# Expert stage of a mixture-of-experts layer: float32 transposes, with the high and low parts split off behind them

**Profiler page.** How to read it: one execution, slowest core, us unless ns; L and a number is a source line. 1 busy time by engine, 2 the same in 40 slices (tenths; PEclk the granted TensorE clock), 3 DMA queues, 4 the chain that set the end, 5 groups by cost and what they waited for, 6 DMA issues and landing times. The chain is left out here.

```text
span 4373.4 us, 68437 instructions
## 1 busy us (share of the span) xinstructions
PE 3827.3 (88%) x20294; PEld 3198.5 (73%) x20295; DVE 2177.2 (50%) x4001; ACT 1319.9 (30%) x2759; POOL 1347.6 (31%) x1278
## 2 busy tenths in 40 slices
PE   6999999999994778999939999999999999999900
PEld 4878778878783666888728788887888888888800
DVE  4655655655556853333386445525455664500056
ACT  4333333333321112222213333333333333333311
POOL 1322322322322100000034344434444444433256
PEclk9999999999996888999959999999999999999955
DMA  3000000000001013333236454535454554411188
GB/s 113 30 29 20 29 29 20 29 29 20 29 25 55 0 70 139 132 126 130 106 115 217 169 179 172 197 119 182 153 188 176 208 205 154 172 48 58 43 303 320
DMA packets 180453, 496.43 MB, mean 114 GB/s; under 512 B 15728, under 2 KB 26868, under 8 KB 179832
## 3 DMA queue, kind: packets, MB, share of 16 engines
q1 hardware_dynamic: 139160, 345.42, 23.0%
q0 software_dynamic: 22896, 83.37, 5.3%
q10 hardware_dynamic: 18288, 66.59, 3.8%
HBM read 374.22 MB, written 121.11 MB: 113 GB/s over the span
## 5 line engine op out<-in xcount | busy, mean ns | idle before, releaser
L1987 DVE CAST w_hi<-w_raw 128x2048 fp32r<-128x2048 f32 x192 | 305.2, 1590 | 721.2 <-ACTq L2070 400.5
L2146 PE MATMUL e_bank<-w_hi,e_xT_hi 128*128 x1520 | 609.2, 401 | 29.2 <-DVE w_lo L1989 27.3
L2148 PE MATMUL e_bank<-w_hi,e_xT_lo 128*128 x1520 | 603.6, 397 | 0.0
L2147 PE MATMUL e_bank<-w_lo,e_xT_hi 128*128 x1520 | 603.1, 397 | 0.0
L737 PE MATMUL a_bank<-a_w_hi,a_xT_hi 128*128 128x512 f32 (+1 forms) x1280 | 502.4, 393 | 72.7 <-DVE a_xT_lo L542 72.7
L1989 DVE TENSOR_TENSOR w_lo<-w_raw,w_hi 128x2048 fp32r<-128x2048 f32 x192 | 533.3, 2777 | 6.6
L739 PE MATMUL a_bank<-a_w_hi,a_xT_lo 128*128 128x512 f32 (+1 forms) x1280 | 487.9, 381 | 0.0
L738 PE MATMUL a_bank<-a_w_lo,a_xT_hi 128*128 128x512 f32 (+1 forms) x1280 | 485.4, 379 | 0.0
L2021 POOL TENSOR_TENSOR hh<-sg,up 128x512 f32<-128x512 f32 x95 | 133.3, 1403 | 767.0 <-ACT up L2085 389.5
L2146 PEld LDWEIGHTS e_bank<-w_hi,e_xT_hi 128*128 128x128 f32 x1520 | 287.6, 189 | 95.2 <-issue 30.4
L737 PEld LDWEIGHTS a_bank<-a_w_hi,a_xT_hi 128*128 128x128 f32 x1280 | 246.8, 193 | 132.7 <-DVE a_xT_lo L542 51.8
(11 more groups left out here) (403 smaller groups left out, 7087.9 us busy)
## 6 DMA issues: line engine op xcount, KB each, us to landing
w_raw<-in_w_gate SPq DMA_DIRECT2D x64, 1024.0 KB, 5.3
w_raw<-in_w_up SPq DMA_DIRECT2D x64, 1024.0 KB, 5.4
w_raw<-in_w_down SPq DMA_DIRECT2D x64, 1024.0 KB, 5.8
experts_dram<-ys ACTq DMA_DIRECT2D x95, 512.0 KB, 2.6
a_x<-in_x SPq DMA_DIRECT2D x32, 512.0 KB, 3.9
m_x<-in_x SPq DMA_DIRECT2D x32, 512.0 KB, 4.6
x_dram<-m_x SPq DMA_DIRECT2D x32, 512.0 KB, 2.6
xn_dram<-m_xn SPq DMA_DIRECT2D x32, 512.0 KB, 2.9
```

The lines of the kernel that those rows point to most:

```text
L1987: V.tensor_copy(w_hi[:, part, :], raw[r][:]).then_inc(w_hi_ready, 1)
L2146: nc.tensor.matmul(out[:], lhs_hi[:, k, :], hi, start=k == 0, stop=False)
L2147: nc.tensor.matmul(out[:], lhs_hi[:, k, :], lo, start=False, stop=False)
L2148: ins = nc.tensor.matmul(out[:], lhs_lo[:, k, :], hi, start=False, stop=k == blocks - 1)
```

**Old kernel.**

| What | us |
|---|---|
| median of 3 runs | 4374.55 |
| lowest and highest run | 4368.55, 4380.36 |
| span of the profiled execution | 4373.4 |
| TensorE matmul busy in the span | 3827.3 (88%) |
| TensorE weight load busy | 3198.5 (73%) |
| VectorE busy | 2177.2 (50%) |
| ScalarE busy | 1319.9 (30%) |
| GpSimd busy | 1347.6 (31%) |

**Computes.**

```python
def run_block(args):
    tb, wb, e = args
    xb = x_ext[tb]
    y = (jax.nn.silu(xb @ w_gate[e]) * (xb @ w_up[e])) @ w_down[e]
    return y * wb[:, None].astype(y.dtype)
```

**Modification.** The transposes of x_hi and x_lo are replaced by one of `xg` itself, in float32, with the transpose instruction (L2119 of the changed program); likewise `hh` in place of h_hi and h_lo (L2127 there). ScalarE evacuates each transposed bank twice: once as float32 to `xT` or `hT`, once rounded to `xT_hi` or `hT_hi`. GpSimd subtracts the second from the first for the low part (L2012 and L2018 there). `xT_hi` and `xT_lo` become two buffers each, by the parity of the block. The rounded identity goes. All transposes of a slot now stand between gate and up, and both halves of down stand together. GpSimd's slot becomes: hT_lo(s-1), gather(s+2), xT_lo(s+1), hh(s). TensorE waits for `xT_lo_ready` before gate and for `hT_lo_ready` before down.

```diff
-        ident, ident_r = sb("e_ident", [P, P]), sb("e_ident_r", [P, P], F32R)
+        ident = sb("e_ident", [P, P])
...
-        x_hi, x_lo = sb("x_hi", [P, D], F32R), sb("x_lo", [P, D], F32R)
-        xT_hi, xT_lo = sb("e_xT_hi", [P, KD, P], F32R), sb("e_xT_lo", [P, KD, P], F32R)
+        xT = sb("e_xT", [P, KD, P])
+        xT_hi = [sb(f"e_xT_hi{j}", [P, KD, P], F32R) for j in range(2)]
+        xT_lo = [sb(f"e_xT_lo{j}", [P, KD, P], F32R) for j in range(2)]
         sg, up, hh = sb("sg", [P, FE]), sb("up", [P, FE]), sb("hh", [P, FE])
-        h_hi, h_lo = sb("h_hi", [P, FE], F32R), sb("h_lo", [P, FE], F32R)
+        hT = sb("e_hT", [P, KF, P])
...
-        uses = [1, 1, 1, 1, 2, 2, 1, 1]
-        bank = [Bank(sem(f"e_full{n}"), sem(f"e_free{n}"), uses[n]) for n in range(8)]
-        consts_in, ident_set = sem("e_consts_in"), sem("e_ident_set")
+        bank = [Bank(sem(f"e_full{n}"), sem(f"e_free{n}"), 1) for n in range(8)]
+        consts_in = sem("e_consts_in")
...
             def gather(s):
                 if not (isinstance(s, int) and s == 0):
-                    pool.wait_ge(x_lo_ready, s)
+                    bank[XT + 1].wait_full(pool, s - 1, 0)
...
-            def split_x(s):
-                pool.wait_ge(x_in, s * 16 + 16)
-                pool.wait_ge(x_hi_ready, s + 1)
+            def split_x(s, j):
+                pool.wait_ge(xT_hi_ready, s + 1)
+                if not (isinstance(s, int) and s < 2):
+                    bank[UP].wait_full(pool, s - 2, 0)
+                nc.gpsimd.tensor_tensor(xT_lo[j][:], xT[:], xT_hi[j][:], ALU.subtract).then_inc(xT_lo_ready, 1)
+
+            def split_h(s):
+                pool.wait_ge(hT_hi_ready, s + 1)
                 if not (isinstance(s, int) and s == 0):
-                    bank[XT + 1].wait_full(pool, s - 1, 1)
-                nc.gpsimd.tensor_tensor(x_lo[:], xg[:], x_hi[:], ALU.subtract).then_inc(x_lo_ready, 1)
-
-            def split_h(s, first):
-
+                    bank[DOWN + 1].wait_full(pool, s - 1, 0)
+                nc.gpsimd.tensor_tensor(hT_lo[:], hT[:], hT_hi[:], ALU.subtract).then_inc(hT_lo_ready, 1)
+
+            def multiply(s, first):
                 bank[GATE].wait_free(pool, s + 1, 0)
                 bank[UP].wait_free(pool, s + 1, 0)
                 if not first:
-                    pool.wait_ge(h_lo_ready, s)
+                    bank[HT].wait_full(pool, s - 1, 0)
                 nc.gpsimd.tensor_tensor(hh[:], sg[:], up[:], ALU.mult).then_inc(hh_ready, 1)
-                pool.wait_ge(hh_ready, s + 1)
-                pool.wait_ge(h_hi_ready, s + 1)
-                if not first:
-                    bank[HT + 1].wait_full(pool, s - 1, 0)
-                nc.gpsimd.tensor_tensor(h_lo[:], hh[:], h_hi[:], ALU.subtract).then_inc(h_lo_ready, 1)
 
             def slot(s, j, i, before, after, after2):
+                if before:
+                    split_h(s - 1)
                 if after2:
                     gather(s + 2)
-                split_h(s, not before)
-                if after2:
-                    split_x(s + 2)
+                if after:
+                    split_x(s + 1, 1 - j)
+                multiply(s, not before)
...
+            def evac_xT(s, j):
+                for k in range(2):
+                    part = slice(4 * k, 4 * k + 4)
+                    bank[XT + k].wait_full(act, s, 0)
+                    if k == 0 and not (isinstance(s, int) and s == 0):
+                        act.wait_ge(xT_lo_ready, s)
+                    nc.scalar.activation(xT[:, part, :], b[XT + k][:].rearrange("p (k n) -> p k n", k=4), ACT.Copy)
+                    nc.scalar.activation(xT_hi[j][:, part, :], b[XT + k][:].rearrange("p (k n) -> p k n", k=4),
+                                               ACT.Copy).then_inc(bank[XT + k].free, 1)
+                bank[XT + 1].wait_free(act, s + 1, 0)
+                act.sem_inc(xT_hi_ready, 1)
...
+            def evac_hT(s):
...
+                    act.wait_ge(hT_lo_ready, s)
+                    bank[DOWN + 1].wait_full(act, s - 1, 0)
+                nc.scalar.activation(hT[:], b[HT][:].rearrange("p (k n) -> p k n", k=KF), ACT.Copy)
+                nc.scalar.activation(hT_hi[:], b[HT][:].rearrange("p (k n) -> p k n", k=KF), ACT.Copy)\
+                    .then_inc(bank[HT].free, 1)
+                bank[HT].wait_free(act, s + 1, 0)
+                act.sem_inc(hT_hi_ready, 1)
...
                     evac_hT(s - 1)
+                if after:
+                    evac_xT(s + 1, 1 - j)
                 bank[UP].wait_full(act, s, 0)
                 act.sem_inc(blocks_through[1], 1)
                 nc.scalar.activation(up[:], b[UP][:], ACT.Copy).then_inc(bank[UP].free, 1)
-                if after:
-                    evac_xT(s + 1, 0)
-                act.wait_ge(hh_ready, s + 1)
-                if before:
-                    bank[HT].wait_full(act, s - 1, 0)
-                    act.wait_ge(h_lo_ready, s)
-                nc.scalar.activation(h_hi[:], hh[:], ACT.Copy).then_inc(h_hi_ready, 1)
                 if before:
                     evac_y(s - 1, 1 - j, i - 1 + j, 0)
-                if after:
-                    evac_xT(s + 1, 1)
-                if after2:
-                    split_x(s + 2)
-                if before:
                     evac_y(s - 1, 1 - j, i - 1 + j, 1)
...
+            def transpose_x(s):
+                pe.wait_ge(x_in, s * 16 + 16)
                 for k in range(2):
-                    bank[XT + k].wait_free(pe, s, part)
-                    transpose(bank[XT + k], b[XT + k], (x_hi, x_lo)[part], range(4 * k, 4 * k + 4))
+                    bank[XT + k].wait_free(pe, s, 0)
+                    for c in range(4):
+                        ins = nc.tensor.transpose(b[XT + k][:, c * P:(c + 1) * P],
+                                                  xg[:, (4 * k + c) * P:(4 * k + c + 1) * P], ident[:])
+                    ins.then_inc(bank[XT + k].full, 1)
 
             def transpose_h(s):
-                pe.wait_ge(h_lo_ready, s + 1)
-                for k, part in enumerate((h_hi, h_lo)):
-                    bank[HT + k].wait_free(pe, s, 0)
-                    transpose(bank[HT + k], b[HT + k], part, range(KF))
+                pe.wait_ge(hh_ready, s + 1)
+                bank[HT].wait_free(pe, s, 0)
+                for c in range(KF):
+                    ins = nc.tensor.transpose(b[HT][:, c * P:(c + 1) * P], hh[:, c * P:(c + 1) * P], ident[:])
+                ins.then_inc(bank[HT].full, 1)
...
-            def begin_down(s):
+            def both_down(s):
                 expert = load_expert(s)
                 at = load_slot(s, 2)
                 pe.wait_ge(w_split, expert * 6 + (6 + RAW))
-                for k in range(2):
-                    bank[HT + k].wait_free(pe, s + 1, 0)
-                return at
+                pe.wait_ge(hT_lo_ready, s + 1)
+                for n in range(2):
+                    down(s, n, at)
 
             def slot(s, j, i, before, after, after2):
                 expert = load_expert(s)
-                for k in range(2):
-                    bank[XT + k].wait_free(pe, s + 1, 0)
-                first(s, GATE, expert)
+                pe.wait_ge(xT_lo_ready, s + 1)
+                first(s, j, GATE, expert)
                 if before:
                     transpose_h(s - 1)
-                first(s, UP, expert)
                 if after:
-                    transpose_x(s + 1, 0)
+                    transpose_x(s + 1)
+                first(s, j, UP, expert)
                 if before:
-                    at = begin_down(s - 1)
-                    down(s - 1, 0, at)
-                if after:
-                    transpose_x(s + 1, 1)
-                if before:
-                    down(s - 1, 1, at)
-
-            def prologue():
-                transpose_x(0, 0)
-                transpose_x(0, 1)
+                    both_down(s - 1)
...
```

More of the change, by code:

```diff
@@ L1928, in run_experts @@
         x_in = sem("e_x_in")
-        x_hi_ready, x_lo_ready = sem("x_hi_ready"), sem("x_lo_ready")
-        hh_ready, h_hi_ready, h_lo_ready = sem("hh_ready"), sem("h_hi_ready"), sem("h_lo_ready")
+        xT_hi_ready, xT_lo_ready = sem("e_xT_hi_ready"), sem("e_xT_lo_ready")
+        hh_ready, hT_hi_ready, hT_lo_ready = sem("hh_ready"), sem("hT_hi_ready"), sem("hT_lo_ready")
         y_out = [sem(f"e_y_out{j}") for j in range(2)]
@@ L2028, in slot @@
             def slot(s, j, i, before, after, after2):
+                if before:
+                    split_h(s - 1)
                 if after2:
                     gather(s + 2)
-                split_h(s, not before)
-                if after2:
-                    split_x(s + 2)
+                if after:
+                    split_x(s + 1, 1 - j)
+                multiply(s, not before)
             def prologue():
-                for s in range(2):
-                    gather(s)
-                    split_x(s)
@@ L2040, in _ @@
```

(54 more changed lines are left out.)

6 lines of the change are left out of this document (removed).

**Outcome.** New time over old: 0.975, so faster.

The changed kernel takes 4262.44 us, median of 4 runs (4260.35 to 4268.63), against 4371.82 for the kernel before (4 runs): a ratio of 0.975, interval 0.9736 to 0.9764, or 109 us.

What follows compares the result with a forecast made beforehand. TensorE was taken as the bound. From 4374.55 us, -124.8 for transposes, +41 for waits on GpSimd, +1 for the tail and -2.4 at stalls gave -85, so 4289 us; range 4244 to 4325.

Steps and rivals of the forecast that it cites:

- TensorE is the bound, and a float32 transpose costs what a float32r one does: In the edited stage's slots TensorE is always busy; either transpose costs 0.111 us, so a slot goes from 19.46 to 18.13.
- The saving of 124.8: On TensorE, 1124 of the 1140 transposes left out save 0.111 us each, 124.8 us off.
- A new wait of TensorE on GpSimd, in 28 slots and no others: Ahead of the next slot, TensorE waits for xT_lo where a weight burst runs: 14 plus 14 slots, 41 us on.
- Two-block slots 0.5 late: In 14 slots of two-block experts, xT_lo ends at +17.9 and the next product starts at +18.7, 0.5 us late.
- The reaction of TensorE: From xT_lo's end to the start of the next slot's first product: 0.8 us, with handoff 0.14 and slot load 0.30.
- Longer experts' slots 2.4 late: In 14 slots of experts with more than two blocks, xT_lo waits for a w_lo; product at +20.5, 2.4 us late.
- hT_lo from +7.75: GpSimd's subtraction for h starts 7.75 us into the slot, after ScalarE's hT_hi and two handoffs of about 0.14.
- The bounds: Each burst slot's lateness lies between 0, with xT_lo in time, and one further w_lo, 2.29 us more.
- the prediction's first rival: xT_lo finds a free turn and the chain is in time, with no waits: 4248 us, chance 0.30.
- The tail, +1: In the tail a GpSimd subtraction stands between the last h transposes and down, replacing 4 transposes: 1 us on.
- The stall slots, -2.4: At the two one-block stalls the first CAST no longer runs beside x_lo, 2.45 before, 1.22 alone: 2.4 us off.
- The clock rival: Stretches of 12 float32 transposes in 94 slots lower TensorE's clock: 1.27 us a slot, 4494 us, chance 0.06.

Runs made afterwards that it cites:

- e3: The changed kernel with every transpose of xg made twice into the same place, 20 float32 transposes in a row instead of 12; 4323.97 us.
- e9: The changed kernel with a one-column fill and a wait for it on GpSimd between the gather's issue and the subtraction to xT_lo; 4315.46 us.
- e4: The changed kernel with VectorE's subtraction to w_lo made on 64 of 512 columns, so its result is not the reference's; 4239.73 us.
- e7: The changed kernel with index copy and gather for s+2 ahead of the subtraction to hT_lo on GpSimd; 4285.15 us.
- e1: The changed kernel with the gather for block s+2 moved behind the subtraction to xT_lo(s+1) on GpSimd; 4276.58 us.

**Why the prediction came out as it did.**

- *TensorE is the bound, and a float32 transpose costs what a float32r one does*: right. 0.111 was taken, 0.109 is seen after and in e3. The slot is 18.10 where 18.13 was said.
- *The saving of 124.8*: right, 125 for the 92 slots behind the start.
- *A new wait of TensorE on GpSimd, in 28 slots and no others*: right, 28 waits, none without a burst. The rule that the prediction cites from the Trainium skill ("GPSIMD Engine Reference", section 8) is borne out here: xT_lo takes 3.69 us instead of 2.39 when it meets a w_lo, whose two inputs both lie in SBUF.
- *Two-block slots 0.5 late*: right, 0.52 at 3328.91. The walk had xT_lo start at +15.5 and end at +17.9; it ended at +17.5. The reaction of TensorE was put at 0.8 and is 1.11. The two misses cancelled, so the 0.5 is in part luck.
- *Longer experts' slots 2.4 late*: this step failed; they are 0.66 late. The prediction let xT_lo arrive at +15.4, behind the start of a w_lo at +15.1, and wait for that w_lo until +17.4. The sequence up to that point came as walked. But the 0.24 us between gather and xT_lo was borrowed from another pair of operations, and is 0.03 there; xT_lo then came at +15.25, 0.12 behind w_lo's start, and still went first. Parted from the gather's issue by 0.20 us in e9, it lost the turn, and the slot grew to 20.8 to 21.1, where the prediction had 20.5. What the prediction lacked is that an operation right behind a held-up gather's issue goes ahead of a w_lo whose record has already begun. 14 x 1.7 = 24 us of the 27 us error are this one turn. Smaller terms stand on both sides: 28 x 0.1 us in the slots behind and 1 us of tail that the prediction did not have, against 2.7 us by which its base of 4374.55 lay above the 4371.82 of the comparison, and the next phase's scatter.
- *hT_lo from +7.75*: it starts at +7.65. The handoff of "about 0.14" comes out of the prediction's own rows as 0.11 (3864.14 to 3864.25), and it is taken twice. No turn changed by it.
- *The bounds* of the longer experts' step (0 to one further w_lo) held the truth, and the range with them; e4, where the prediction's first rival is forced, gives 18.10 in all steady slots.
- *The tail, +1*: too small by 1, since TensorE idles 3.45 us there and the products behind start 0.43 apart. *The stall slots, -2.4*: about right; 28.17 became 25.7, 1.1 beyond the 1.36 of any slot, 2.2 for the two; but the two slots behind gained 0.5 less than others, so 1.2 is left.
- *The clock rival*: refuted, also for 20 transposes in a row. The Trainium skill's rule ("TensorE: Matmul & The Clock Gate", Part 4) that the full clock does not engage for transpose-mode, does not show as a lower clock here: 1.00 with twelve and with twenty transposes in a row between products.
- Of the 109 us between the medians, about 104 are in the slots and tail of the profiles; the rest is within the scatter of the next phase.

**What to carry to other kernels.**

Halving the transposes by splitting behind them pays the full time of the transposes left out, if TensorE is the bound. The split then stands between TensorE and its next product, so check who shares an interface with the splitting engine, and put everything that is not needed for that product (here the gather's issue) into an idle time ahead of the chain, with a second buffer if need be. When two engines take turns, a walk through rows gives the number of waits well, and their length only to within one turn: state that as bounds.

**What the runs showed that was not expected.**

- The record of a start does not say who has the turn: xT_lo, 0.12 us behind a w_lo's start and 0.03 behind the gather's issue, went first, while an index copy 0.10 behind one, with GpSimd idle before it, waited. Once GpSimd has its turn, its next operation follows without VectorE in between when it is ready at once (3288.55 and 3290.91, w_lo 5.91 long; in e7 three in a row, w_lo 7.13).
- A small change ahead of one operation is amplified: the fill of 0.11 us, with which xT_lo came 0.17 us later, cost some 2.2 us of TensorE in each of 14 slots, and 1.5 us more in most slots behind through the clock.
- Moving an operation either way out of its place (e1, e7) was worse than leaving it. Only the place at the slot's start, which needed the second buffer, was better.
- From xT_lo's end to the product it takes 1.1 us, of which the load of the ring place is 0.30.
